# Squares of the norm next to each residual update, and merge matmuls ordered by weight pair

### What does this kernel compute?

```python
h = rms_norm(x, norm1_g) * (1 + scale1) + shift1
# branch a: GLU, causal conv (31), LayerNorm, silu; branch b: GELU, LayerNorm, 128x128 mixing, u*v
y_a = a @ w_conv_out                 # 1024 -> 2048
y_b = (u * v) @ w_sgu_out            # 1024 -> 2048
merged = sigmoid(g_A) * y_a + sigmoid(g_B) * y_b    # g_A, g_B: 2048 columns each of h @ w_in
x = x + gate1 * (merged @ w_out)
h = rms_norm(x, norm2_g) * (1 + scale2) + shift2
...                                  # up, conv (3), silu(gate) * value
x = x + gate2 * (ff @ w_down)
return rms_norm(x, final_g)
```

### Which lines change?

The squares of the norm behind the output projection are issued one by one behind each residual update, and go to `ub` and `a2` instead of `sqm`. Those of the final norm are also issued behind each residual update, still to `sqm`. In the merge, the loop goes by pairs of chunks: gates and gMLP groups of both chunks first, then both conv groups, then all evictions; before, each chunk had its four groups and its evictions in turn.

```diff
+        def sq_sqm(k):
+            return sqm[:, k, :], [("sqm", k)]
+        def sq_alt(k):
+            if k < CC:
+                return ub[:, k, :], [("ub", k)]
+            return a2[:, k - CC, :], r_a2(k - CC)
+        def sq_chunk(k, T, bufn):
+            ap, res = bufn(k)
+            P.op("act", lambda e, k=k, ap=ap: e.activation(out=ap[:, :T], in_=xT[:, k, :T], func=AF.Square),
+                 reads=[("x", k)], writes=res)
-        def rms_to_h(T, gfn, shift_m0, dname=None):
-            for k in range(KC):
-                P.op("act", ... out=sqm[:, k, :T], in_=xT[:, k, :T], func=AF.Square ...)
+        def rms_to_h(T, gfn, shift_m0, dname=None, bufn=sq_sqm, sq_done=False):
+            if not sq_done:
+                for k in range(KC):
+                    sq_chunk(k, T, bufn)
             bk, bres = bank()
-            mm_group(bk[:, :T], [(onesD[:], sqm[:, k, :T]) for k in range(KC)], ...)
+            mm_group(bk[:, :T], [(onesD[:], bufn(k)[0][:, :T]) for k in range(KC)], ...)
...
-            for j in range(KC):
-                if j % 2 == 0:
-                    cur_blocks["ga"] = load_block(w_in_d[16 + j // 2])
-                    cur_blocks["gb"] = load_block(w_in_d[24 + j // 2])
-                    cur_blocks["cs"] = load_pair(w_co_d[j // 2], w_so_d[j // 2])
-                mm_group(bkga ...); mm_group(bkgb ...); mm_group(bkyb ...); mm_group(bkya ...)
-                # two sigmoids (ACT), two products and a sum (DVE) of this chunk
+            for jp in range(KC // 2):
+                sga_, rga = load_block(w_in_d[16 + jp])
+                sgb_, rgb = load_block(w_in_d[24 + jp])
+                scs, rcs = load_pair(w_co_d[jp], w_so_d[jp])
+                for jj in range(2):
+                    mm_group(bkga ...); mm_group(bkgb ...); mm_group(bkyb ...)
+                for jj in range(2):
+                    mm_group(bkya ...)
+                for jj in range(2):
+                    # two sigmoids (ACT), two products and a sum (DVE) of chunk 2 * jp + jj
...
                     out=xT[:, j, :T], in0=bk[:, :T], scalar=MOD(32 + j), in1=xT[:, j, :T], op0=ALU.mult, op1=ALU.add),
+                sq_chunk(j, T, sq_alt)
-            rms_to_h(T, G2P, 48)
+            rms_to_h(T, G2P, 48, bufn=sq_alt, sq_done=True)
...
                         out=xT[:, j, :T], in0=bk[:, :T], scalar=MOD(80 + j), in1=xT[:, j, :T], op0=ALU.mult, op1=ALU.add),
+                    sq_chunk(j, T, sq_sqm)
-                rstd, rres_ = rms_to_h(T, None, 0)
+                rstd, rres_ = rms_to_h(T, None, 0, sq_done=True)
```

More of the change, by code:

```diff
@@ L328, in ada_rest @@
             VEC.extend(["mod2", "g2p"])
-        def rms_to_h(T, gfn, shift_m0, dname=None):
-            for k in range(KC):
-                P.op("act", lambda e, k=k: e.activation(out=sqm[:, k, :T], in_=xT[:, k, :T], func=AF.Square),
-                     reads=[("x", k)], writes=[("sqm", k)])
+        def sq_sqm(k):
[12 more added lines that the diff above has]
+                    sq_chunk(k, T, bufn)
             bk, bres = bank()
-            mm_group(bk[:, :T], [(onesD[:], sqm[:, k, :T]) for k in range(KC)],
-                     reads=["onesD"] + [("sqm", k) for k in range(KC)], bankres=bres)
+            mm_group(bk[:, :T], [(onesD[:], bufn(k)[0][:, :T]) for k in range(KC)],
+                     reads=["onesD"] + sum([bufn(k)[1] for k in range(KC)], []), bankres=bres)
             rstd, rres_ = longs[0], ("L", 0)
@@ L341, in rms_to_h @@
             if dname is not None:
-                dbg(dname + "_sq", sqm[:, :, :T], [("sqm", k) for k in range(KC)])
                 dbg(dname + "_rstd", rstd[:, :T], [rres_])
@@ L532, in do_tile @@
                      reads=[ltr] + VEC, writes=r_a2(j))
-            cur_blocks = {}
-            for j in range(KC):
-                if j % 2 == 0:
-                    cur_blocks["ga"] = load_block(w_in_d[16 + j // 2])
-                    cur_blocks["gb"] = load_block(w_in_d[24 + j // 2])
-                    cur_blocks["cs"] = load_pair(w_co_d[j // 2], w_so_d[j // 2])
-                (sga_, rga), (sgb_, rgb) = cur_blocks["ga"], cur_blocks["gb"]
-                scs, rcs = cur_blocks["cs"]
-                csv = scs[:, :].rearrange("p (h k c) -> p h k c", h=2, c=256)
[L543 to L572, removed]
@@ new lines, in do_tile @@
+            for jp in range(KC // 2):
+                sga_, rga = load_block(w_in_d[16 + jp])
+                sgb_, rgb = load_block(w_in_d[24 + jp])
+                scs, rcs = load_pair(w_co_d[jp], w_so_d[jp])
+                csv = scs[:, :].rearrange("p (h k c) -> p h k c", h=2, c=256)
+                bks = {}
+                for jj in range(2):
+                    for nm in ("ga", "gb", "yb"):
+                        bks[(nm, jj)] = bank()
+                    bkga, brga = bks[("ga", jj)]
+                    bkgb, brgb = bks[("gb", jj)]
+                    bkyb, bryb = bks[("yb", jj)]
+                    mm_group(bkga[:, :T], [(wv256(sga_)[:, k, jj * 128:(jj + 1) * 128], hT[:, k, :T]) for k in range(KC)],
+                             reads=[rga] + HALL, bankres=brga)
+                    mm_group(bkgb[:, :T], [(wv256(sgb_)[:, k, jj * 128:(jj + 1) * 128], hT[:, k, :T]) for k in range(KC)],
+                             reads=[rgb] + HALL, bankres=brgb)
+                    mm_group(bkyb[:, :T], [(csv[:, 1, k, jj * 128:(jj + 1) * 128], ub[:, k, :T]) for k in range(CC)],
+                             reads=[rcs] + [("ub", k) for k in range(CC)], bankres=bryb)
+                for jj in range(2):
+                    bks[("ya", jj)] = bank()
+                    bkya, brya = bks[("ya", jj)]
+                    mm_group(bkya[:, :T], [(csv[:, 0, k, jj * 128:(jj + 1) * 128], a2[:, k, :T]) for k in range(CC)],
+                             reads=[rcs] + sum([r_a2(k) for k in range(CC)], []), bankres=brya)
+                for jj in range(2):
+                    j = 2 * jp + jj
+                    bkga, brga = bks[("ga", jj)]
+                    bkgb, brgb = bks[("gb", jj)]
+                    bkyb, bryb = bks[("yb", jj)]
+                    bkya, brya = bks[("ya", jj)]
+                    sa, sar = tmp()
+                    sb_, sbr = tmp()
+                    P.op("act", lambda e, j=j, bkga=bkga, sa=sa: e.activation(
+                        out=sa[:, :T], in_=bkga[:, :T], func=AF.Sigmoid, bias=V("b_ga", j), scale=1.0),
+                        reads=VEC, writes=[brga, sar])
+                    P.op("act", lambda e, j=j, bkgb=bkgb, sb_=sb_: e.activation(
+                        out=sb_[:, :T], in_=bkgb[:, :T], func=AF.Sigmoid, bias=V("b_gb", j), scale=1.0),
+                        reads=VEC, writes=[brgb, sbr])
+                    P.op("dve", lambda e, bkyb=bkyb, sb_=sb_: e.tensor_tensor(out=sb_[:, :T], in0=sb_[:, :T], in1=bkyb[:, :T],
+                                                                              op=ALU.mult),
+                         reads=[sbr], writes=[bryb, sbr])
+                    P.op("dve", lambda e, bkya=bkya, sa=sa: e.tensor_tensor(out=sa[:, :T], in0=sa[:, :T], in1=bkya[:, :T],
+                                                                            op=ALU.mult),
+                         reads=[sar], writes=[brya, sar])
+                    P.op("dve", lambda e, j=j, sa=sa, sb_=sb_: e.tensor_tensor(out=sqm[:, j, :T], in0=sa[:, :T], in1=sb_[:, :T],
+                                                                               op=ALU.add),
+                         reads=[sar, sbr], writes=[("sqm", j)])
```

### What does the profiler show before the change?

The page is one execution under the profiler, slowest core; times in us unless marked ns, Lnnn a source line. Parts: engine busy times, 40 slices in busy tenths (PEclk is TensorE's granted clock), DMA queues, the critical chain, the costliest instruction groups (busy, mean ns, idle before and its releaser), DMA issues.

```text
span 4885.1 us, 54976 instructions; the slowest of 8 cores (4863.5 to 4885.1 us)
## 1 busy us (share of the span) xinstructions
PE 3768.7 (77%) x21208; PEld 1847.0 (38%) x21208; DVE 1617.5 (33%) x3013; ACT 932.0 (19%) x1409; POOL 333.8 (7%) x636
## 2 busy tenths in 40 slices
PE   1522328897888957798899948897999488979997
PEld 1422324343444424343344414343444143434443
DVE  0300023412555212521654024224561234126521
ACT  0100021212222102211332021213330212123310
POOL 0000000010000000000000100000000000000000
PEclk9755659999999988899999979999999799989998
DMA  9999875287666685278697855486887662778876
GB/s 163 171 160 153 145 140 108 47 144 123 111 115 111 118 178 101 38 127 149 116 152 130 153 127 91 75 151 117 152 145 133 150 110 46 143 120 152 154 124 127
DMA packets 110705, 619.12 MB, mean 127 GB/s; under 512 B 10352, under 2 KB 12656, under 8 KB 56176
## 3 DMA queue, kind: packets, MB, share of 16 engines
q0 software_dynamic: 91008, 578.85, 68.4%
q1 hardware_dynamic: 19440, 36.75, 2.3%
HBM read 1177.60 MB, written 16.78 MB: 244 GB/s over the span
## 4 chain that ended last, share of the span: by engine, by line
PE 62%; DMA 20%; DVE 8%; ACT 5%; issue 4%; DVEq 0%; ACTq 0%; SPq 0%; POOLq 0%; POOL 0%
PE bank L266 62%; DMA slot<-w_co 6%; DMA slot<-w_ada 5%; DMA slot<-w_so 4%; DMA xTs<-xT 2%; DMA slot<-w_in 1%; ACT sqm L332 1%; ACT hT L352 1%; DMA slot<-w_out 1%; DVE R L686 1%; DVE long L340 1%; DVE dg L403 1%; ACT tmp L640 1%; DVE tmp L643 1%; DVE tmp L646 1%
## 5 line engine op out<-in xcount | busy, mean ns | idle before, releaser
L266 PE MATMUL bank<-hT,slot 128*128 128x512 bf16 (+1 forms) x10112 | 2124.1, 372 | 212.0 <-ACT hT L352 89.9
L266 PEld LDWEIGHTS bank<-hT,slot 128*128 128x128 bf16 x10112 | 978.0, 101 | 1299.6 <-issue 247.0
L266 PE MATMUL bank<-R,slot 128*128 128x512 bf16 (+1 forms) x3456 | 760.2, 380 | 59.7 <-ACT R L530 39.8
L266 PEld LDWEIGHTS bank<-R,slot 128*128 128x128 bf16 x3456 | 338.3, 100 | 467.8 <-issue 89.4
L640 ACT ACTIVATE tmp<-bank,vecs_s 128x512 f32<-128x512 f32 x352 | 273.5, 777 | 594.0 <-PE bank L266 588.9
L643 DVE SCALAR_TENSOR_TENSOR tmp<-bank,vecs_s,tmp 128x511 f32<-128x511 f32 x352 | 263.5, 749 | 333.8 <-ACT tmp L640 319.5
L332 ACT ACTIVATE sqm<-xTs 128x512 bf16<-128x512 f32 (+1 forms) x224 | 114.2, 572 | 1073.4 <-DVE xTs L679 590.8
L646 DVE SCALAR_TENSOR_TENSOR tmp<-bank,vecs_s,tmp 128x510 f32<-128x510 f32 x352 | 263.6, 749 | 37.3 <-DVE tmp L643 0.9
L266 PE MATMUL bank<-sqm,slot 128*128 128x512 bf16 (+1 forms) x1280 | 245.7, 359 | 31.8 <-DMA slot<-w_out 23.4
L266 PE MATMUL bank<-R,dg 128*128 128x512 bf16 (+1 forms) x1240 | 244.7, 358 | 28.8 <-DVE dg L403 19.1
L266 PE MATMUL bank<-sqm,onesD 128*128 128x512 bf16 (+1 forms) x224 | 66.1, 470 | 247.4 <-ACT sqm L332 247.4
(11 more groups left out here) (92 smaller groups left out, 1870.0 us busy)
## 6 DMA issues: line engine op xcount, KB each, us to landing
slot<-w_up POOLq DMA_DIRECT2D x176, 1024.0 KB, 8.4
slot<-w_in POOLq DMA_DIRECT2D x160, 1024.0 KB, 12.8
slot<-w_dn POOLq DMA_DIRECT2D x128, 704.0 KB, 8.7
slot<-w_ada POOLq DMA_DIRECT2D x48, 1024.0 KB, 29.9
slot<-w_out POOLq DMA_DIRECT2D x40, 1024.0 KB, 14.3
slot<-w_co POOLq DMA_DIRECT2D x40, 512.0 KB, 7.2
slot<-w_so POOLq DMA_DIRECT2D x40, 512.0 KB, 6.2
xTs<-xT SPq DMA_DIRECT2D x4, 4096.0 KB, 27.2
```

Source lines behind the costliest of these rows:

```text
L266: last = e.matmul(psap, lhsT=l, rhs=r, start=(i == 0), stop=(i == n - 1))
```

### What were the times without the change?

| | before |
|---|---|
| time, median of 3 runs | 4902.33 us (4886.87 to 5386.31) |
| profiled execution: time, span of its slowest core | 4886.93 us, 4885.1 us |
| PE busy | 3768.7 us (77%) |
| DVE, ACT, POOL busy | 33%, 19%, 7% |
| DMA | 619.12 MB, mean 127 GB/s |
| chain that ended last | PE 62%, DMA 20%, DVE 8%, ACT 5% |
| PE's longest idle cause: squares (L332) | 247.4 us in 13 waits |
| PE idle for the second half of the conv/gMLP slot (w_so) | 84.3 us in 33 waits |
| merge of the third tile, 2089 to 2249 us | granted clock 1.00, DMA share 0.84, 142 GB/s |

### What did the forecast say?

The prediction took TensorE, the engine ending last in both changed places, as the bound. Terms of 20, 3, 40 and 3 us summed to 66 us off 4887 to 4902, hence 4828 us; range 4800 to 4868 us.

### Faster or slower?

The edit saved 1.9% of the run time.

| | before | after |
|---|---|---|
| time, median of 10 runs | 4900.15 us | 4806.59 us |
| profiled execution: time, span of its slowest core | 4886.93 us, 4885.1 us (core 7) | 4792.07 us, 4790.4 us (core 0) |
| ratio to before | | 0.9812, 95% interval 0.9789 to 0.9834 |

Executions in which one die ran at a lower clock are in both medians but not in the ratio. By the ratio the kernel is 1.9% faster, some 92 us.

What follows compares the result with a forecast made beforehand.

Steps and rivals of the forecast that it cites:

- The squares: Norm behind the output projection: other buffers cut TensorE's idle time and speed the ones matmuls, 40 us for four large tiles.
- The slot: Merge of the large tiles: conv and gMLP weights' slot comes free 1.73 us earlier, saving 20 of about 23 us.
- The 128-token tile: Short tile: 3 us from the slot, where transfers themselves set the pace, and 3 us from the squares.
- the final norm gains nothing: Final norm: no gain from the change, since its squares already ran ahead.
- The way to the other side: Merge: later conv groups hold slot and banks; each pair loses 2 us, 64 against 43 won: 4915 us; slower by over 2%: 0.03.

### Why was the prediction right in its range, and what it left out?

**The outcome.** The change makes the kernel 1.9% faster (ratio 0.9812, 0.9789 to 0.9834; median 4806.59 us). The main cause is that the first conv group of each merge no longer stops TensorE until the LayerNorm of branch a is done: with only the first weight pair of each merge reordered the kernel was 0.9% faster, and the stage from the LayerNorm sums to the second norm, summed over the four large tiles, lost 47.0 us of the 95.4 us that the whole change takes off it. Second come the squares, moved out of the buffer that the output projection reads: alone 0.7%, 40.6 us of the stage. Third the slot of the conv and gMLP weights, which comes free earlier: with pairs two to eight alone reordered 0.3%, 11.1 us.

**The total, right in its range and too small.** The prediction was 4828 us, from 66 us off, in a range of 4800 to 4868 us; the measured median is inside it by 6.6 us only, the profiled execution of 4792.07 us lies below it, and the gain is about 92 us. That the range held is in part luck: it was wide enough for a term that the sum did not have. The prediction gave 0.07 to a gain over 2%, and the interval of the ratio reaches to 2.1%.

**The term left out.** For the merge the prediction followed one consequence of the new order, the slot. It did not ask what the first conv group waits for. TensorE's waits in the kernel before had the answer: 39.8 us in 4 waits for the normalised chunks of branch a, one per large tile, none of them in the sum. The LayerNorm takes 18.75 us from the first gate matmul to the last chunk; three groups of matmuls cover 8.6 us of it and six cover 17.3 us. So a tile gains 9.96 - 1.32 = 8.6 us of idle time. There is more: behind the stop the eight conv matmuls took 3.37 us from start to start and the next gates 7.40 us; after, eight take 1.73 us (half of the 3.45 us for sixteen) and the gates 6.90 us. That makes 8.6 + 1.6 + 0.5 = 10.7 us a tile, 43 us for four, of the 47.0 us measured with only the first pair reordered. With that pair alone the wait for the chunks fell from 39.8 to 5.6 us; with the seven others alone it stayed at 39.8 us.

**The slot: mechanism right, size off.** The prediction held that the slot is released one conv group (1.73 us) sooner and took 20 of about 23 us of stalls in the large tiles, a figure from the slowest core. The stalls did shrink, from 19.2 to 2.2 us as the median of the cores. But the time did not follow in full: with pairs two to eight alone reordered the stalls fell by 13.8 us and the stage by 11.1 us. So the term of 20 us came to 11.1 us, or to 12.9 us if it is taken as what the whole new order gives beyond the first pair.

**The 128-token tile: nothing.** For it 3 us were forecast from the slot and 3 us from the squares. The slot's wait there was 61.7 us before and 62.0 us after (median of the cores), so the transfers themselves set its pace, as the prediction said, and the 3 us were not there. The idle time ahead of its ones matmuls fell from 3.6 to 1.2 us, but the tile's stage took no less, 227.5 us before and 228.6 us after (median of the cores, which differ by 9 to 12 us in one run). Neither term appears.

**The squares: right.** 40 us for the four large tiles were forecast (7.2 us of idle time and 2.8 us of faster matmuls each), and with the squares alone moved the stage lost 40.6 us. The idle time ahead of the ones matmuls, which sum the squares, fell by 8.77 - 1.89 = 6.9 us a tile. The matmuls gained less than was forecast, 5.8 - 3.6 = 2.2 us a tile, because the 6.40 us stood near the top of the 5.0 to 6.6 us that the tiles of the eight cores show. These two make 36 us; that the total came so close is partly luck. It was also right that the final norm gains nothing: its squares had already run ahead, because the down projection does not read the buffer that they overwrite, and its ones matmuls waited 1.84 us a tile both before and after.

**The way to the other side.** The prediction feared that later conv groups would hold the slot and the banks, at 2 us a pair. Nothing of it appears: with pairs two to eight alone reordered the slot's wait went down by 13.4 us, and in the merges of the large tiles TensorE shows no wait for a bank that is yet to be emptied. The only cost seen is at the end of the merge, where the wait for the last merged chunk went from 8.4 to 10.2 us in all, before and after:

```profile
PE bank L266 <- DVE sqm L570: 8.4, 5, 1.8
```

```profile
PE bank L266 <- DVE sqm L589: 10.2, 5, 2.5
```

### What carries over to other kernels?

When groups of matmuls are reordered, list what each group waits for at its first use after every stage boundary, not only in the steady state: here the first pair of eight gave 47.0 of the 59.9 us that the merge's new order took off the stage. Independent matmuls belong between a producer on the other engines and its consumer until their time covers the producer's latency (18.75 us here, against 8.6 and then 17.3 us). And a scratch buffer that the running matmuls still read puts the next stage's first step behind their end; another buffer that is already dead was free to take, and the wait went from 8.77 to 1.89 us a tile.

### What did the runs show of the hardware?

A stop costs more than its idle time. These lines give, for stretches of core 0, the busy time of TensorE's matmuls, its weight loads, VectorE, ScalarE and GpSimd, then the granted clock, the DMA share and GB/s: before, the idle time ahead of the ones matmuls, the ones matmuls, the stop before the first conv group, and that group.

```profile
2303.70:2312.30 8.60, 0.00 (x0) 0.00 (x0) 0.75 (x1) 8.42 (x16) 0.53 (x1) 0.65 0.85 157
2312.40:2318.00 5.60, 5.59 (x16) 1.93 (x16) 0.00 (x0) 0.00 (x0) 0.00 (x0) 0.64 0.00 0
2070.20:2080.10 9.90, 0.00 (x0) 0.00 (x1) 8.19 (x13) 7.10 (x10) 0.00 (x0) 0.70 0.00 0
2080.10:2083.50 3.40, 3.37 (x9) 1.17 (x10) 0.69 (x1) 2.45 (x3) 0.00 (x0) 0.50 0.00 0
```

And after: the short idle time ahead of the ones matmuls, and those matmuls.

```profile
2264.30:2266.10 1.80, 0.00 (x0) 0.00 (x0) 0.75 (x1) 0.63 (x1) 0.53 (x1) 1.00 0.98 168
2266.10:2269.80 3.70, 3.61 (x16) 1.50 (x16) 0.00 (x0) 0.00 (x0) 0.00 (x0) 1.00 0.95 173
```

After 8.6 and 9.9 us without matmuls the granted clock had fallen to half, the lower level of 1.2 GHz, in part or all of the next matmuls (mean 0.64 and 0.50); after 1.8 us it stayed at the upper one (1.00). That is worth 2 us a tile at the ones matmuls on this core (5.6 against 3.6 us) and 1.6 us at the conv group. Over the stage of the four large tiles TensorE's busy time for the same matmuls fell from 945.0 to 926.7 us (median of the cores), about a fifth of the 95.4 us; with only the first pair reordered it fell to 935.6 us, with the squares alone moved to 934.3 us, and with pairs two to eight alone, where no long stop goes away, it stayed at 946.1 us.

The Trainium skill, "Perfetto Trace Analysis", section "Matmul Optimizations", says that the matmul engine scales its power with its utilization, so that matmuls should come back to back in batches; this case's trace agrees as far as the clock shows it, with the 0.50 and 1.00 just shown.
